# Second mixer's preparation: new order of the head scalings, and rates, mixing parts and products on other engines

### What does this kernel compute?

```python
proj = h @ w_in
z, q_mem = proj[..., :RW_SHIFT], proj[..., RW_SHIFT:]
z_prev = pad(z)[:, :-1]
z = z + (z_prev - z) * mu
r, k, v, zw, za, zg = split(z)
w_log = -softplus(-(w0 + tanh(zw) @ w2)) - 0.5
decay = exp(-exp(w_log))
a = sigmoid(a0 + za @ a2)
g = sigmoid(zg) @ g2
kk = k * k_k
kk = kk / max(sqrt(sum(kk * kk, per head)), 1e-12)
k = k * (1 + (a - 1) * k_a)
y = wkv7_scan(r, decay, k, v, -kk, kk * a)       # 12 heads of 64
y = groupnorm(y) * lnx_w + lnx_b
bonus = sum(r * k * r_k, per head) * v
out = (y + bonus) * g
cross = softmax(q_mem . k_mem / 8) . v_mem        # 4 heads of 64
x = x + concat(out, cross) @ w_o
```

### Which lines change?

The mixing of the six late z units becomes z_shifted * mu + z * (1 - mu), with the second product on ScalarE; 1 - mu and 1 - k_a are made once, and the rate 1 + (a - 1) k_a is one ScalarE operation per tile. The two GpSimd products with e_neg go to VectorE. In each step VectorE runs `finish` (the head scaling of the attention) before `prepare` (the operations over all heads). The spread of the key norm (kb) is one step later. ScalarE evacuates the bonus sums, and VectorE multiplies them with v among the merges of the first pair. Token rows of b and k and the scores of pair 0 are placed before crT, the rows of v after it; the first four token-row units share banks 4 and 5.

```diff
@@ -271,6 +271,8 @@
     nmax = tiny(2 * 12).rearrange("p (u q) -> p u q", q=QT)
     coef = tiny(2 * 12).rearrange("p (u q) -> p u q", q=QT)
     PAIRS = [("sel", i) for i in range(NT)] + [("win", i) for i in range(NT)] + [("mem0", i) for i in range(2)]
+    mu_rest = small[:, small_at[0]:small_at[0] + 20]
+    rate_rest = small[:, small_at[0] + 20:small_at[0] + 20 + NT]
     pair_sum = tiny(4 * len(PAIRS)).rearrange("p (s h q) -> p s h q", h=2, q=QT)
     pair_max = tiny(4 * len(PAIRS)).rearrange("p (s h q) -> p s h q", h=2, q=QT)
     pair_coef = tiny(4 * len(PAIRS)).rearrange("p (s h q) -> p s h q", h=2, q=QT)
@@ -475,11 +477,11 @@
                 unit(f"g2_{i}")
         if j == 0:
             unit("kn")
-        if j in (1, 7):
+        if j in (2, 7):
             for i in range(3):
-                unit(f"kb_{i}" if j == 1 else f"bs_{i}")
-    unit("crT")
-
+                unit(f"kb_{i}" if j == 2 else f"bs_{i}")
+
+    EARLY_Z, LATE_Z = 5, ["z0", "z1", "z2", "z6", "z7", "z8"]
     PR = range(2)
     SCORE_BLOCKS = [(j, p) for j in range(3) for p in range(2)]
     turn_t, turn_e = [0], [0]
@@ -516,12 +518,21 @@
     LAST_HOPS = [("u", 2), ("late", 2), ("z", 3), ("u", 3), ("late", 3)]
     CROSS_AFTER = {("late", 2): 1, ("z", 3): 2, ("late", 3): 3}
     HOP_UNITS = {"z": z_units, "u": u_units, "late": late_units}
-    for pr in PR:
-        for w in range(3):
+    def row_units(pr, parts):
+        for w in parts:
             for h in range(2):
-                unit(f"tr{pr}_{w}_{h}", 1, upper=True)
+                unit(f"tr{pr}_{w}_{h}", 1, upper=True, at=4 + h if (pr, w) in ((0, 0), (0, 1)) else None)
+
+    def score_units(pr):
         for j, p in SCORE_BLOCKS:
             unit(f"sc{pr}_{j}_{p}", 1)
+
+    row_units(0, (0, 1))
+    score_units(0)
+    unit("crT")
+    row_units(0, (2,))
+    row_units(1, range(3))
+    score_units(1)
     for pr in PR:
         first_units(pr)
         for s in MERGES:
@@ -759,9 +770,6 @@
 
         pool.wait_ge(sem("csum_ready"), 1)
         pool.tensor_tensor(sg, csum, sg, ALU.subtract).then_inc(tick(own, "cexc_ready"), 1)
-        pool.wait_ge(sem("bk_ready"), 1)
-        pool.tensor_tensor(b_fm, b_fm, e_neg, ALU.mult)
-        pool.tensor_tensor(k_fm, k_fm, e_neg, ALU.mult).then_inc(tick(own, "bk_scaled"), 1)
 
         for pr in PR:
             pool.wait_ge(*evacuated(f"sc{pr}_2_1"))
@@ -1013,10 +1021,23 @@
 
             half = [slice(q * CH, (q + 1) * CH) for q in range(2)]
 
-            def token_rows(pr):
+            def cross_turn():
+
+                begin("crT")
+                pe.wait_ge(sem("o_read"), MH)
+                for a in range(2):
+                    for qt in range(QT):
+                        ins = pe.transpose(bank_of("crT")[:, a * S + qt * P:a * S + (qt + 1) * P],
+                                           cross[:, qt, a * P:(a + 1) * P], ident)
+                ins.then_inc(unit_done, 1)
+
+            def token_rows(pr, parts):
 
                 tok = slice(pr * P, (pr + 1) * P)
-                for w, src in enumerate((b_fm, k_fm, v_fm)):
+                for w in parts:
+                    src = (b_fm, k_fm, v_fm)[w]
+                    if w == 2:
+                        pe.wait_ge(sem("zmix_ready"), 11)
                     for h in range(2):
                         name = f"tr{pr}_{w}_{h}"
                         begin(name)
@@ -1171,9 +1192,12 @@
 
             hops = {"z": state_sums, "u": chunk_rows, "late": chunk_out}
             pe.wait_ge(sem("wkv_ready"), 1)
-            for pr in PR:
-                token_rows(pr)
-                chunk_scores(pr)
+            token_rows(0, (0, 1))
+            chunk_scores(0)
+            cross_turn()
+            token_rows(0, (2,))
+            token_rows(1, range(3))
+            chunk_scores(1)
             for pr in PR:
                 first_sums(pr)
                 for li, s in enumerate(MERGES):
@@ -1424,10 +1448,10 @@
 
         def z_with_memory(step):
 
-            fm_unit(("z0", "z1", "z2", "z6", "z7", "z8")[step], fm)
+            fm_unit(LATE_Z[step], fm)
             if step == 0:
                 head_sums("kn", kk_sq, "sumsrc_ready", 0)
-            if step == 1:
+            if step == 2:
                 pe.wait_ge(sem("knorm_ready"), 1)
                 head_spread("kb", knorm)
             if step == 4:
@@ -1444,13 +1468,6 @@
         out_gate()
         pe.wait_ge(*evacuated("qm1"))
         attention("mem1", z_with_memory)
-        begin("crT")
-        pe.wait_ge(sem("o_read"), MH)
-        for a in range(2):
-            for qt in range(QT):
-                ins = pe.transpose(bank_of("crT")[:, a * S + qt * P:a * S + (qt + 1) * P],
-                                   cross[:, qt, a * P:(a + 1) * P], ident)
-        ins.then_inc(unit_done, 1)
         wkv()
         pe.wait_ge(*evacuated("o3c"))
         for j in range(3):
@@ -1806,11 +1823,33 @@
         ahead("f0_out10")
         root(3)
         flat = lambda a: a.rearrange("p i t -> p (i t)")
+        zs = zshift[:, :].rearrange("p (b a t) -> p b a t", b=2, a=2)
+        zd = zdelta[:, :].rearrange("p (a t) -> p a t", a=2)
+
+        def z_kept(step):
+
+            name = LATE_Z[step]
+            act.wait_ge(*evacuated(name))
+            act.wait_ge(sem("zmix_ready"), EARLY_Z + step)
+            for a in range(2):
+                i = 2 * int(name[1:]) + a
+                ins = act.activation(zd[:, a, :], zs[:, (EARLY_Z + step) % 2, a, 1:S + 1], copy, scale=mu_rest[:, i:i + 1])
+            ins.then_inc(tick(own, "z_kept"), 1)
+
         def z_with_memory(step):
 
-            ahead(("z0", "z1", "z2", "z6", "z7", "z8")[step])
+            ahead(LATE_Z[step])
+            if step == 0:
+                act.wait_ge(sem("rest_ready"), 2)
+            z_kept(step)
             if step == 0:
                 evac("kn", knorm[0:H, :], ACT.Sqrt, src=bank_of("kn")[0:H, 0:S])
+                for i in range(NT):
+                    ins = act.activation(csum[:, i, :], iclr[:, i, :], ACT.Identity, bias=rate_rest[:, i:i + 1], scale=V("rw_k_a", i))
+                ins.then_inc(tick(own, "rate_ready"), 1)
+            if step == 5:
+                for j in range(3):
+                    evac(f"bs_{j}", flat(bonus[:, 2 * j:2 * j + 2, :]))
 
         ahead("z9")
         ahead("z10")
@@ -1838,8 +1877,6 @@
         act.wait_ge(sem("cexc_ready"), 1)
         act.activation(flat(sg), flat(sg), ACT.Exp, scale=-C0).then_inc(tick(own, "exps_ready"), 1)
         attention("mem1", z_with_memory, True)
-        act.wait_ge(*filled("crT"))
-        act.activation(fm[0][:, 6:8, :], two("crT"), copy).then_inc(tick(own, "cross_hi"), 1)
 
         def act_hop(hop, c):
 
@@ -1852,6 +1889,9 @@
 
         for pr in PR:
             for w in range(3):
+                if pr == 0 and w == 2:
+                    act.wait_ge(*filled("crT"))
+                    act.activation(fm[0][:, 6:8, :], two("crT"), copy).then_inc(tick(own, "cross_hi"), 1)
                 for h in range(2):
                     evac(f"tr{pr}_{w}_{h}", kbv_tm[pr][:, w, h * 384:(h + 1) * 384], src=bank_of(f"tr{pr}_{w}_{h}")[:, 0:384])
         for pr in PR:
@@ -2143,7 +2183,7 @@
                 ins = dve.tensor_scalar(dst, o_bank(n)[:, o:o + w], coef[:, n, qt:qt + 1], None, ALU.mult)
             ins.then_inc(tick(own, "o_read"), 1)
 
-        def attention(which, between=None, to_end=False):
+        def attention(which, between=None, to_end=False, after=None):
             st = STAGES[which]
             lag = 1
             for n in range(st[0], st[-1] + lag + 2):
@@ -2153,6 +2193,8 @@
                     between(n - st[0])
                 if n - lag - 1 in st:
                     finish(n - lag - 1)
+                if after:
+                    after(n - st[0])
             dve.wait_ge(*last(own))
 
         def low_hidden(j, base):
@@ -2393,6 +2435,14 @@
             dve.tensor_tensor(z[rows, 0:n, 1:S + 1], two(name)[rows, 0:n, :], scaled_pair()[rows, 0:n, :],
                               ALU.mult).then_inc(freed(own, name), 1)
             ahead(name)
+            if name in LATE_Z:
+                dve.wait_ge(sem("z_kept"), LATE_Z.index(name) + 1)
+                for a in range(2):
+                    ins = dve.scalar_tensor_tensor(out=dsts[2 * j + a], in0=z[:, a, 0:S], scalar=V("rw_mu", 2 * j + a),
+                                                   in1=zd[:, a, :], op0=ALU.mult, op1=ALU.add)
+                ins.then_inc(tick(own, "zmix_ready"), 1)
+                dve.wait_ge(*last(own))
+                return
             dve.wait_ge(*last(own))
             dve.tensor_tensor(zd[rows, 0:n, :], z[rows, 0:n, 0:S], z[rows, 0:n, 1:S + 1], ALU.subtract).then_inc(tick(own), 1)
             dve.wait_ge(*last(own))
@@ -2404,48 +2454,46 @@
             ins.then_inc(tick(own, "zmix_ready"), 1)
             dve.wait_ge(*last(own))
 
-        def z_with_memory(step):
-
-            mix(("z0", "z1", "z2", "z6", "z7", "z8")[step])
```

(55 more changed lines are left out.)

### Where does the old version spend its time?

The page is one execution under the profiler, slowest core; times in us unless marked ns, Lnnn a source line. Parts: engine busy times, 40 slices in busy tenths (PEclk is TensorE's granted clock), DMA queues, the critical chain, the costliest instruction groups (busy, mean ns, idle before and its releaser), DMA issues.

```text
span 1265.7 us, 24106 instructions
## 1 busy us (share of the span) xinstructions
PE 1196.6 (95%) x10320; PEld 1101.6 (87%) x10320; DVE 763.1 (60%) x1292; ACT 597.8 (47%) x1010; POOL 34.2 (3%) x39
## 2 busy tenths in 40 slices
PE   5999989999999998799899999999989988999997
PEld 5999878999988877799689998889978986999985
DVE  5565646677647667644666665475743666666644
ACT  4566545444434641333444444354347745444433
POOL 0000000000000102131000000000000000000000
PEclk9999989999999988899899999999989988999999
DMA  9822124867555431001268765636544343667551
GB/s 277 233 84 92 67 68 118 233 190 193 196 199 150 134 100 67 2 4 36 67 188 229 196 176 195 199 114 212 179 133 132 105 162 100 187 180 197 177 193 65
DMA packets 222694, 184.50 MB, mean 146 GB/s; under 512 B 19395, under 2 KB 208081, under 8 KB 222461
## 3 DMA queue, kind: packets, MB, share of 16 engines
q1 hardware_dynamic: 221386, 181.50, 47.9%
q10 hardware_dynamic: 1202, 1.47, 0.4%
HBM read 181.90 MB, written 1.05 MB: 145 GB/s over the span
## 4 chain that ended last, share of the span: by engine, by line
PE 83%; DVE 9%; ACT 3%; DMA 2%; issue 1%; SPq 1%; ACTq 0%; DVEq 0%
PE bank L798 23%; PE bank L799 22%; PE bank L800 22%; DVE w_lo L2079 3%; PE bank L1093 2%; PE bank L1314 1%; ACT w_hi L1622 1%; PE bank L1077 1%; PE bank L1298 1%; PE bank L1290 1%; DMA ring<-in_w_ffn_in 1%; SPq L739 1%; DMA ring<-in_nsa_w_in 1%; PE bank L942 1%; PE bank L946 1%
## 5 line engine op out<-in xcount | busy, mean ns | idle before, releaser
L2079 DVE TENSOR_TENSOR w_lo<-ring,w_hi 128x1024 fp32r<-128x1024 f32 x326 | 383.2, 1217 | 258.6 <-ACT w_hi L1622 258.4
L1622 ACT ACTIVATE w_hi<-ring 128x1024 fp32r<-128x1024 f32 x326 | 323.5, 1042 | 412.1 <-PE bank L800 394.6
L798 PE MATMUL bank<-act_hi,w_hi 128*128 128x256 f32 (+1 forms) x1512 | 427.4, 283 | 6.4 <-issue 3.4
L799 PE MATMUL bank<-act_lo,w_hi 128*128 128x256 f32 (+1 forms) x1512 | 423.6, 280 | 0.0
L800 PE MATMUL bank<-act_hi,w_lo 128*128 128x256 f32 (+1 forms) x1512 | 423.0, 280 | 0.0
L798 PEld LDWEIGHTS bank<-act_hi,w_hi 128*128 128x128 f32 (+1 forms) x1512 | 285.1, 189 | 10.9 <-issue 7.3
L799 PEld LDWEIGHTS bank<-act_lo,w_hi 128*128 128x128 f32 (+1 forms) x1512 | 284.7, 188 | 0.2
L800 PEld LDWEIGHTS bank<-act_hi,w_lo 128*128 128x128 f32 (+1 forms) x1512 | 284.6, 188 | 0.2
L798 PE MATMUL bank<-w_hi,act_hi 128*128 128x256 f32 (+1 forms) x448 | 141.3, 315 | 5.5 <-DVE act_lo L2047 2.5
L799 PE MATMUL bank<-w_lo,act_hi 128*128 128x256 f32 (+1 forms) x448 | 137.8, 308 | 0.0
L800 PE MATMUL bank<-w_hi,act_lo 128*128 128x256 f32 (+1 forms) x448 | 137.8, 308 | 0.0
(11 more groups left out here) (315 smaller groups left out, 1288.5 us busy)
## 6 DMA issues: line engine op xcount, KB each, us to landing
ring<-in_w_ffn_in SPq DMA_DIRECT2D x88, 512.0 KB, 5.2
ring<-in_w_in SPq DMA_DIRECT2D x28, 1024.0 KB, 5.2
ring<-in_w_ffn_out SPq DMA_DIRECT2D x22, 1024.0 KB, 4.9
ring<-in_rw_w_in SPq DMA_DIRECT2D x11, 1024.0 KB, 5.2
ring<-in_w_gate SPq DMA_DIRECT2D x22, 512.0 KB, 4.0
ring<-in_w_up SPq DMA_DIRECT2D x22, 512.0 KB, 5.2
ring<-in_w_down SPq DMA_DIRECT2D x11, 1024.0 KB, 4.8
ring<-in_w_o SPq DMA_DIRECT2D x8, 1024.0 KB, 4.9
```

The source lines that it names most:

```text
L798: pe.matmul(o, ahl[0], bhl[0], start=first, stop=False)
L799: pe.matmul(o, ahl[0], bhl[1], start=False, stop=False)
L1622: act.activation(w_hi[:, (m % SPLITS) * SLOT + lo:(m % SPLITS) * SLOT + hi], ring[:, r * SLOT + lo:r * SLOT + hi], copy).then_inc(tick(own ...
L2079: dve.tensor_tensor(w_lo[:, c], ring[:, r * SLOT + lo:r * SLOT + hi], w_hi[:, c].bitcast(F32), ALU.subtract).then_inc(tick(own, "lo_ready" ...
```

### How long did it take before?

| what | value |
|---|---|
| median of three runs | 1270.6 us (1267.6 to 1275.32) |
| the profiled execution, its time | 1267.52 us |
| its span | 1265.7 us |
| granted TensorE clock, mean | 0.971 |
| PE, weight loads (PEld), DVE, ACT, POOL busy | 95%, 87%, 60%, 47%, 3% |
| weight split on VectorE (L2079), mean of 326 | 1.217 us |
| weight copy on ScalarE (L1622), mean of 326 | 1.042 us |
| chain that ended last, shares | PE 83%, DVE 9%, ACT 3%, DMA 2% |

### Faster or slower?

The kernel now needs 1.1% less time.

The changed kernel takes 1257.7 us (median, 1251.9 to 1263.7) against 1270.6 us (1267.6 to 1275.3): ratio 0.9894, 95% interval 0.9866 to 0.9923, or 13 us less with 10 to 17 in the interval. The forecast was 1257 us.

The account below looks back on a forecast made before the run. Between about 440 and 530 us TensorE is nearly always the engine waited on, but stands still for VectorE. Waits 11.6 + clock 4 + GpSimd 1 - new costs 3 = 13.6 us, from 1270.6 to about 1257 us, between 1249 and 1266.

Parts of the forecast that it names:

- The waits, 11.6 us expected: 440 to 530 us: TensorE's waits on VectorE go, 3.0 reciprocal, 4.4 head scalings, 4.2 last scaling ahead of the cross turn.
- the step that failed: Spread a step later, scalings before the long operations, pair 0's rows and scores before the cross turn remove 11.6 us of waits.
- stays hidden under the weight products: zdelta subtractions and rate operations leave VectorE, two head-wide products of about 1.8 us come to it, hidden under weight products.
- The cross turn, 4.2 us: TensorE's wait for the last head scaling ahead of the cross turn, 4.2 us, goes as pair 0's rows and scores precede it.
- GpSimd's products, 1 us expected: 480 to 490 us: beside GpSimd VectorE's two weight splits lose 3.4 us, mostly in waits already counted; 1 us added.
- The clock, 4 us expected: Two stages, 460 to 470 and 510 to 520 us, lose 3.4 us each to the slow clock; about 4 of 6.8 back.
- after such gaps the clock falls: After TensorE's waits on VectorE the granted clock falls to 0.66, in 460 to 470 and 510 to 520 us, stretching busy time.
- New costs, 3 us expected: Pair 0's second token rows wait for ScalarE, 1.5 us; bonus products among pair 0's merges give back 1.5 us.
- The wait of the second token rows for ScalarE: Pair 0's second token rows reuse two banks and wait for ScalarE, which first evacuates three bonus sums: 1.5 us.
- The round trips through ScalarE: Six z mixes via ScalarE delay weight splits 2 us each: 12 us back, merges add 4, about 1273 us; slower 0.04.

### Why was the prediction right in its time, and wrong on what brings it?

The main cause of the gain: work that stood in VectorE's queue in front of the few results TensorE waits for (the key-norm reciprocal, the head scalings) went to ScalarE or behind them. From the scaling of z5 (the projection unit ahead of the six late ones) up to the merges TensorE's idle time fell from 14.8 to 4.0 us and its busy time, less often at the slow clock, from 84.2 to 78.8 us. The stage, from the same scaling up to the group means, fell from 171.7 to 156.2 us. Two changes do this, and either is nearly enough. With the rates, the mixing parts and the bonus sums moved to ScalarE, the three changes of order undone and GpSimd's products kept, the kernel took 1260.4 us, ratio 0.9896 (0.9865 to 0.9928), nearly the whole effect of the change (0.9894). With the new order alone the ratio was 0.9915 (0.9884 to 0.9947). These intervals overlap, so the kernels are told apart by TensorE's waits, in us, from one profile each. The fifth column is its waits for a PSUM bank in the token rows and the chunk scores, which ScalarE or VectorE has to empty first:

| kernel | reciprocal | head scalings | ahead of the cross turn | row and score banks | idle time up to the merges |
|---|---|---|---|---|---|
| before | 3.0 | 4.4 | 4.2 | 3.0 | 14.8 |
| new order alone | 0 | 6.3 | 0 | 4.2 | 11.0 |
| all moved work, the three changes of order undone | 0 | 2.1 | 2.6 | 2.4 | 7.3 |
| work on ScalarE alone | 0 | 2.6 | 2.6 | 2.3 | 7.8 |
| GpSimd's products on VectorE alone | 3.0 | 2.6 | 4.2 | 3.1 | 13.0 |
| changed, scalings behind the long operations | 0 | 0.8 | 0 | 4.2 | 5.2 |
| changed, cross turn ahead of the rows | 0 | 0 | 2.6 | 2.8 | 6.0 |
| changed | 0 | 0 | 0 | 3.8 | 4.0 |

- **The waits, 11.6 us expected.** The sum took away the waits for the reciprocal (3.0), the head scalings (4.4) and the last scaling ahead of the cross turn (4.2). All went. The 3.0 us at the score banks before were in no term; 3.8 us at row and score banks stand there now. Idle time fell by 10.8 us net. This size was right.
- **What removes them: the step that failed.** The prediction put the removal down to the new order ("the scalings run before the long operations") and priced what VectorE gives up and takes over at nothing ("stays hidden under the weight products"), beside 1 us for GpSimd's products. The order alone did take away the waits for the reciprocal and ahead of the cross turn, but one head scaling was awaited for 6.3 us, and idle time fell by 3.8 us only. The moved work alone took off 7.5 us of idle time, and 7.0 of them came with GpSimd's products left in place. And with the changed kernel's scalings put back behind the long operations, a wait of only 0.8 us returned and the kernel took 1258.4 us. So the 4.4 us at the head scalings went mostly by the moved work, not by the place of the scalings.
- **Two halves that overlap.** The order alone gave a ratio of 0.9915, the moved work alone 0.9894, and they do not add, since both take away the wait for the reciprocal. Before, rate operations of 1.67 and 1.76 us stood right in front of it, and it ended 23.9 us into the stage. With the order alone both stand behind it, it ends at 20.5 us, and the spread asks for it a step later. With the work on ScalarE alone it ends at 20.0 us; there, of these two, only the 1.67 us went to ScalarE, while the 1.76 us, still on VectorE, were put off as well.
- **The cross turn, 4.2 us.** Put back ahead of the rows in the changed kernel, it waited 2.6 us and idle time rose by 2.0 us. With the work on ScalarE alone it was 2.6 us too: there VectorE no longer multiplies the bonus sums (1.89 us) in front of the last head scaling.
- **GpSimd's products, 1 us expected.** Moved alone they took 1.8 us off the idle time and 3.7 off the stage, and the kernel's ratio was 0.9945 (0.9919 to 0.9971), so 4 to 10 us; on top of the work on ScalarE idle time fell by 0.5 us and the ratio did not change. Beside them two weight splits took 5.77 us, without them 2.36. The Trainium skill, "SBUF — State Buffer", section "Who interferes with whom", says that a VectorE instruction with two inputs in SBUF contends with a GpSimd instruction that reads SBUF; the trace agrees, and a z scaling beside them, with one input in PSUM, kept its 0.68 us. With the new order alone the wait of 6.3 us stood right behind such splits, 6.27 us long; by the 3.9 us that they took over 2.36, up to that much of it may be GpSimd's. This is an estimate: the new order with only GpSimd's products moved was not run.
- **The clock, 4 us expected.** TensorE's busy time for the same matmuls fell by 5.4 us and the clock loss up to the merges from 11.9 to 5.0 us, but not where the prediction had half of it. The slow stretch near the key-norm spread stayed, at 3.4 us lost before and after: before it followed a gap of 3.0 us, in the changed kernel it came with TensorE busy for 10.00 of 10 us. Columns are the window, its length, busy us (count) of PE, weight loads, DVE, ACT and POOL, the granted clock, the DMA share and GB/s:

```profile
470.00:475.00 5.00, 5.00 (x32) 4.23 (x31) 3.83 (x5) 1.66 (x5) 0.00 (x0) 1.00 0.59 210
475.00:480.00 5.00, 5.00 (x25) 4.11 (x23) 4.59 (x9) 2.53 (x5) 0.00 (x0) 0.63 0.23 50
480.00:485.00 5.00, 5.00 (x33) 5.00 (x32) 4.06 (x9) 0.87 (x4) 0.00 (x0) 0.69 0.39 160
```

  In front of it stood the spread (12 matmuls on 12 rows), four transposes and eight 64-column products. With the new order alone the same three groups ran back to back in the same order, and the clock stayed full: the four score matmuls behind them took 1.13 us, against 1.85 in the changed kernel. First the changed kernel, then the new order alone:

```profile
475.06 1.00 PE L976 MATMUL bank<-vmem,sbuf_pt 128*128 128x64 f32 x8
475.99 1.85 PE L950 MATMUL bank<-kmem,qmem 64*128 64x256 f32 x4
```

```profile
470.25 1.00 PE L979 MATMUL bank<-vmem,sbuf_pt 128*128 128x64 f32 x8
471.18 1.13 PE L953 MATMUL bank<-kmem,qmem 64*128 64x256 f32 x4
```

  The later stretches shrank instead, from 8.4 us lost between 490 and 530 us to 1.7 between 500 and 520. So "after such gaps the clock falls" was too simple, and that this term came near its size is in part luck: the loss of kernels with the same matmuls differed by 3.4 us.
- **New costs, 3 us expected.** The wait of the second token rows for ScalarE was 2.1 us against 1.5. The merges took 73.4 us against 72.7, but they took 72.6 to 73.4 in the five kernels with the bonus products among them and 72.4 to 72.7 in the three without, so these cost less than the 1.5 us expected, 0.7 at most between these two profiles.
- **The round trips through ScalarE,** named as the strongest way to a slower kernel, cost two waits of 1.0 us on VectorE and none on TensorE.

What stays open: rates, mixing parts and bonus sums were moved to ScalarE together and were not tried one by one; the rate product was put off in every kernel that gained 9 us or more, and was not put off alone. The stage lengths, waits and idle times are each from one profile. Stage differences near 3 us between the kernels are not read as effects, since the changed kernel and the one with only its scalings put back, which have the same TensorE work, differed by 3.4 us in clock loss.

### What carries over to other kernels?

Where a matmul waits for a small result of another engine, look at what stands right in front of that result in its queue. Moving that work to an idle engine and asking for the result later are two cures of one wait: measure each alone before you add them. Where the clock's losses come in lumps, compare idle time stage by stage, not only the length of the stage.

### What did the runs show of the hardware?

- The slow clock came also with no gap: TensorE busy 5.00 of 5 us, granted clock 1.00 and then 0.63, right after matmuls on few rows or columns. It did not always come there: after the same three groups of matmuls, back to back, the clock stayed at 1.00 in the kernel with the new order alone. Its loss up to the merges varied: 5.0 us in the changed kernel, 1.6 us in the kernel with only the scalings put back, whose matmuls are the same. The Trainium skill, "TensorE: Matmul & The Clock Gate", section "What's actually happening", says that the number of slow matmuls differs between runs of one kernel. No two traces of one kernel are shown here; between these two kernels of equal matmuls the traces agree with it.
- VectorE's two weight splits took 5.76 to 6.27 us beside GpSimd's products and 2.36 us without, so GpSimd work of 7.9 us (483.05 to 490.92) cost VectorE 3.4 to 3.9 us. In the kernel before the first split took 1.31 us and the second 4.54, which ended 1.1 us after GpSimd's second product; that product took 4.52 us where the first took 3.49. So each engine lost time to the other. Least, mean and longest ns of the two splits, then GpSimd's products (start us, us):

```profile
L2079 DVE TENSOR_TENSOR w_lo<-ring,w_hi x2: 1306/2923/4540, 486.3 to 487.5; 128x1024 fp32r<-128x1024 f32 x2
```

```profile
483.00 3.49 POOL L763 TENSOR_TENSOR arena<-arena,rows_tm 128x1536 f32<-128x1536 f32 x1 [43.37 <-DVE arena L2434]
486.43 4.52 POOL L764 TENSOR_TENSOR arena<-arena,rows_tm 128x1536 f32<-128x1536 f32 x1
```
